# Sliding attention: where a gate block, the second queries' turning and the embedding products stand between its units

## The edit

The list of steps is changed and nothing else. Each gate block but the first is used one place later than before, so that the last two move: block 6 goes behind the first seven attention steps, block 7 between the turning and the value product of the third unit. The turning of the second queries goes to the fifth unit. The first four embedding products leave the units and stand with the other four behind the output blocks; the splitting of their input goes behind the last unit.

```diff
-    out += [("qn", 0), ("gate", 0)] + ro[0] + [("gate", 1)] + [("q", 0, b) for b in range(4)]
-    out += [("qn", 1), ("gate", 2)] + ro[1] + [("gate", 3), ("kT",)] + [("q", 1, b) for b in range(4)]
-    out += [("qn", 2), ("gate", 4)] + ro[2][:2] + [("gate", 5), ("qT", 0)] + ro[2][2:]
+    out += [("qn", 0), ("gate", 0)] + ro[0] + [("q", 0, b) for b in range(4)]
+    out += [("qn", 1), ("gate", 1)] + ro[1] + [("gate", 2), ("kT",)] + [("q", 1, b) for b in range(4)]
+    out += [("qn", 2), ("gate", 3)] + ro[2][:2] + [("gate", 4), ("qT", 0)] + ro[2][2:]
...
-    out += [("gate", 6)] + swa[:7] + [("gate", 7), ("qT", 1)]
-    between = {3 + m: [("pp", 1, m)] for m in range(4)} | {10 + m: [("ao", 0, m)] for m in range(6)}
-    body = filled(swa[7:], "a", units, between) + [("ao", 0, 6), ("ao", 0, 7)]
-    k = body.index(("aV", *units[1])) + 1
-    out += body[:k] + [("psp", 1), ("half",)] + body[k:]
+    out += [("gate", 5)] + swa[:7] + [("gate", 6)]
+    between = {2: [("gate", 7)], 4: [("qT", 1)]} | {10 + m: [("ao", 0, m)] for m in range(6)}
+    body = filled(swa[7:], "a", units, between) + [("psp", 1), ("ao", 0, 6), ("ao", 0, 7)]
+    k = body.index(("aV", *units[5])) + 1
+    out += body[:k] + [("half",)] + body[k:]
...
-    out += gated(1, 3, 4)
+    out += gated(1, 3, 0)
```

## The computation

```python
def swa_layer(h, k, v, positions, norm_w, in_w, q_norm_w, sinks, out_w):
    u = rms_norm(h, norm_w)
    q, gate = jnp.split(u @ in_w, 2, axis=-1)
    q = rope(rms_norm(q.reshape(b, s, ATT_HEADS, HEAD_DIM), q_norm_w), positions)
    o = swa_sink_attention(q, k, v, sinks)   # 16 heads of 64, blocks of 128 queries
    return (o * jax.nn.silu(gate)) @ out_w   # 1024 x 1024

def per_layer_embedding(h, p_i, norm_w, gate_w, proj_w):
    g = jax.nn.sigmoid((rms_norm(h, norm_w) @ gate_w).astype(jnp.float32))
    return (g * (p_i @ proj_w).astype(jnp.float32)).astype(h.dtype)
...
h = h + swa_layer(...)
h = h + per_layer_embedding(h, p[i], ...)
```

## Where the time went without the edit

| what | value |
|---|---|
| time, median of 3 runs | 1432.68 us (1432.66 to 1433.53) |
| the profiled execution's own time | 1434.12 us |
| its span | 1431.9 us |
| TensorE busy | 1386.2 us (97%) |
| VectorE, ScalarE, GpSimd busy | 838.8, 652.8, 537.0 us |
| TensorE busy in 600 to 620, 620 to 640, 640 to 660 us | 16.32, 19.30, 18.72 us of 20 |
| TensorE busy in each 20 us from 660 to 740 us | 20.00 us |

### Profiler output for the unedited kernel

One profiled execution on the slowest core, in us unless ns is written; L12 is line 12 of the kernel. 1 busy time (PEld: TensorE's weight loads), 2 busy tenths in 40 slices (PEclk: granted clock), 3 DMA queues, 4 the chain that ended last, 5 costly groups with the idle time before them and its releaser, 6 DMA issues.

```text
span 1431.9 us, 18136 instructions
## 1 busy us (share of the span) xinstructions
PE 1386.2 (97%) x6768; PEld 1095.0 (76%) x6768; DVE 838.8 (59%) x1435; ACT 652.8 (46%) x1108; POOL 537.0 (38%) x288
## 2 busy tenths in 40 slices
PE   8999999999999999989999999999999999999997
PEld 6777878777778878757888887675667888888886
DVE  5576464757567744784676322357756655544754
ACT  6644524535455543684555312335555323223553
POOL 2543554634320034465000333325354555555200
PEclk9999999999999999999999999989999999999998
DMA  5222212222233222211223342131002333333331
GB/s 185 89 74 60 89 60 88 74 59 74 73 90 89 88 88 89 60 60 40 94 88 118 103 132 74 31 103 31 16 28 79 101 90 102 98 94 103 104 89 59
DMA packets 33078, 116.82 MB, mean 82 GB/s; under 512 B 3932, under 2 KB 4316, under 8 KB 32736
## 3 DMA queue, kind: packets, MB, share of 16 engines
q1 hardware_dynamic: 31976, 111.85, 25.5%
q10 hardware_dynamic: 1016, 3.81, 0.8%
HBM read 113.55 MB, written 2.10 MB: 81 GB/s over the span
## 4 chain that ended last, share of the span: by engine, by line
PE 86%; DVE 4%; ACT 4%; issue 2%; POOL 2%; DMA 1%; ACTq 0%; DVEq 0%; POOLq 0%
PE bank L1244 83%; PE bank L1671 1%; PE bank L1514 1%; ACT wsh L847 1%; DMA h<-in_xT 1%; POOL wsl L691 1%; DVE arena L1827 0%; PE bank L1387 0%; POOL arena L749 0%; PE bank L1421 0%; ACT arena L1180 0%; ACT arena L908 0%; DVE arena L2187 0%; DVE arena L2240 0%; POOL arena L756 0%
## 5 line engine op out<-in xcount | busy, mean ns | idle before, releaser
L691 POOL TENSOR_TENSOR wsl<-ring,wsh 128x1024 fp32r<-128x1024 f32 x145 | 352.3, 2430 | 575.4 <-ACT wsh L847 575.3
L847 ACT ACTIVATE wsh<-ring 128x1024 fp32r<-128x1024 f32 x199 | 210.6, 1058 | 505.0 <-PE bank L1244 482.5
L1244 PE MATMUL bank<-parts1h,wsh 128*128 128x512 f32 x728 | 292.2, 401 | 8.6 <-DVE parts1l L1752 2.7
L1244 PE MATMUL bank<-parts0h,wsh 128*128 128x512 f32 x704 | 282.4, 401 | 3.8 <-issue 1.3
L1244 PE MATMUL bank<-parts1l,wsh 128*128 128x512 f32 x728 | 285.2, 392 | 0.0
L1244 PE MATMUL bank<-parts1h,wsl 128*128 128x512 f32 x728 | 285.1, 392 | 0.0
L1244 PE MATMUL bank<-parts0h,wsl 128*128 128x512 f32 x704 | 274.6, 390 | 0.0
L1244 PE MATMUL bank<-parts0l,wsh 128*128 128x512 f32 x704 | 274.4, 390 | 0.0
L1244 PEld LDWEIGHTS bank<-parts1h,wsh 128*128 128x128 f32 x728 | 137.7, 189 | 44.8 <-issue 4.7
L1244 PE MATMUL bank<-arena 128*64 128x128 f32 (+9 forms) x964 | 152.2, 380 | 11.4 <-DVE arena L2240 3.7
L1244 PEld LDWEIGHTS bank<-parts0h,wsh 128*128 128x128 f32 x704 | 132.3, 188 | 38.4 <-issue 6.8
(11 more groups left out here) (305 smaller groups left out, 1840.1 us busy)
## 6 DMA issues: line engine op xcount, KB each, us to landing
ring<-in_wstream SPq DMA_DIRECT2D x206, 512.0 KB, 3.6
arena<-in_alibi ACTq DMA_DIRECT2D x2, 1024.0 KB, 5.0
outT<-arena SPq DMA_DIRECT2D x8, 256.0 KB, 2.8
h<-in_xT SPq DMA_DIRECT2D x2, 256.0 KB, 5.7
h<-in_xT ACTq DMA_DIRECT2D x2, 256.0 KB, 6.5
h<-in_xT SPq DMA_DIRECT2D x1, 512.0 KB, 8.5
h<-in_xT ACTq DMA_DIRECT2D x1, 512.0 KB, 9.7
arena<-in_cmpb ACTq DMA_DIRECT2D x1, 496.0 KB
```

The source lines that it names most:

```text
L691: return nc.gpsimd.tensor_tensor(dst, src, hi.bitcast(F32), ALU.subtract)
L847: nc.scalar.activation(wsh[n % NSET][:, :], src, ACT.Copy).then_inc(*done("high", ("high", L)))
L1244: return nc.tensor.matmul(*args, **kw)
```

## A guess before measuring

TensorE, busy for almost all of the span, was taken to bound the sliding attention. Terms of 0.8 + 1 + 2 = 3.8 us slower led to a forecast of 1436.3 us, range 1432.0 to 1439.5 us.

## Measured

The kernel needs nearly the same time, 0.28% more.

The changed kernel took 1437.10 us, median of 11 runs (1435.28 to 1439.68), against 1432.86 us for the kernel before, also 11 runs: a ratio of 1.0028, 95% interval 1.0020 to 1.0036, or about 4.2 us slower. The profiled execution of the changed kernel, 1435.28 us with a span of 1433.2 us, is the shortest of its 11, and that of the kernel before, 1434.12 us, lies above its median, so the two spans (1431.9 and 1433.2 us) show less of the loss than the medians do. What follows therefore goes by distances inside the attention, not by the spans.

The account below looks back on a forecast made before the run.

Parts of the forecast that it names:

- The size of what could be won: TensorE's waits in the sliding attention, around the first units and before units 7 to 9: at most about 5 us.
- The first queries wait for their banks: One gate block less ahead: first queries reach their banks before VectorE frees the key and value banks, about 0.8 us lost.
- The two table loads: Block 6's silu amid exponentials: two loads, 2.56 us, on ScalarE before the third unit's exponentials; net about 1 us lost.
- The units without filler: Units 3 to 9, only the turning between them: softmax chain and four ScalarE copies hold TensorE up, about 2 us lost.
- The other side: The 5.5 us gate block lets softmax run ahead, later units never starve: ends near 1430.5 us; no separate chance given.
- More products in front of the embedding's sum of squares win nothing: After the output blocks: the sum of squares shows no wait that more embedding products could fill; no gain there.

## Review

### Why the time rose, and where the prediction missed

The time rose by 0.28%, from 1432.86 to 1437.10 us, where 1436.3 us had been forecast, in a range of 1432.0 to 1439.5 us, from a sum of 3.8 us (the forecast time itself is 3.6 us above the 1432.68 us then known). The main cause is that the change moves a silu between exponentials. Only the last gate block is computed with a tanh; when block 6 took its place behind the first exponentials, ScalarE had to load a table for its silu and another for the exponentials behind it, 1.28 us each. With block 6 done by tanh and all else as changed, 1.0028 fell to 1.0008 of the kernel before; with the last block done by silu and all else as before (and without the two instructions that finish its tanh), the time rose to 1.0026. By distances in the traces, from the start of the first gate block to the twelfth unit's turning, the change lost 4.98 us, and 4.40 us of it came back with block 6 done by tanh. The Trainium skill, ScalarE: Activation LUTs, "Table sets: the hidden batching unit", lists tanh in the set of exp, and the traces agree: in the kernel before, the last block's tanh began at 602.37 us and the exponentials at 605.23 us, with no load at either.

- **The size of what could be won: not contradicted, as a bound.** The forecast had at most 5 us of TensorE's waits to win around the units. With the loads taken out and the embedding products put back the moved gate block won 2.1 us by distance, up to the third unit's value product; as much was lost ahead of the first unit and behind the third, and the kernel came level, at 0.9997.
- **The first queries wait for their banks, 0.8 us: right.** With one gate block less in front of them they waited 0.83 us for VectorE to read the keys out of the banks. It is the larger part of the 1.1 us lost before the first unit's turning.
- **The two table loads: mechanism right, size wrong.** The forecast set the loads against the query copies that leave ScalarE and the wait that the moved gate block fills, had the third unit's turning 9.3 us after the gate block's end, and counted 1 us lost. The turning came 9.63 us after it (594.77 to 604.40 us), close, but the stretch from the first unit's turning to the third's value product lost 2.3 us. Of the 1.3 us that were missing, 0.3 us lie ahead of the turning and 1.0 us behind it, and there the term had left out TensorE's clock: after waits of 2.16, 1.57 and 1.25 us it was granted 0.57 on average from 604 to 608 us, and the transposes there took 1.97 us for 1.09 us. Taking the loads out gave back 4.42 us from the first unit's turning to the fourth's, 2.86 us ahead of the third unit's turning and 1.56 us behind it; without them the stretch up to the third unit's value product was 2.1 us shorter than in the kernel before. This is the term that was mis-sized.
- **The units without filler, 2 us: slightly high, and only in part for lack of filler.** By distances 1.6 us were lost between the third unit's value product and the twelfth unit's turning. Waits there rose from 1.96 to 3.66 us. The first two, 0.46 and 0.65 us, lie behind the copies of the second queries, whose delay the forecast had named. Putting the four embedding products back took 1.1 us of waiting away, but gave back only 0.6 us by distance and moved the ratio only from 1.0028 to 1.0022, which the intervals don't separate. The other 1.0 us stayed, with waits of 1.12 us for those copies and 1.42 us ahead of the tenth unit's value product.
- **The other side, a gate block that lets the softmax run ahead so that no unit starves: half true.** The third, fourth and fifth unit didn't wait at all behind the gate block; its lead was used up at the sixth.
- **More products in front of the embedding's sum of squares win nothing: right.** From 680 to 740 us TensorE had no idle time before, and the same products only moved there.

That the sum, 3.8 us, came near the measured 4.2 us is in part luck. The steps measured by distance are 1.1, 2.3 and 1.6 us for 0.8, 1 and 2 us, so the clock's part was missing and the units' term a little too large; and the distances add up to 5.0 us, the medians to 4.2 us.

What stays open is the exact size of the loads: 4.4 us by distances, 2.9 us by the ratios with the embedding products moved and 3.5 us with them back. A difference of two such ratios is uncertain by about 1.7 us (an estimate from the intervals), so the measures don't contradict each other. The lower clock also falls elsewhere, and differently from run to run: the trace before has 0.96 from 760 to 800 us, the changed one 1.00, the one with block 6's tanh 0.96 again; from 1080 to 1120 us they have 1.00, 1.00 and 0.91. So the spans of the changed kernel and of the one with block 6's tanh are alike, 1433.2 and 1433.3 us, for all that was won around the units; whether the clock elsewhere hangs on the loads isn't shown.

### What to carry to other kernels

When steps are reordered, look at which function each one calls on ScalarE, and not only at what it waits for: a step that used to stand among its own kind may be the one that separates two runs of another table. A special form written for one place (here the tanh of the last block) belongs to the place and not to the block: each block that comes to stand among the exponentials needs it. (No run here gave block 6 the whole form; the run that gave it a tanh left out the multiplication and the halving that complete it.) Price a new wait ahead of dense matmuls with the clock after it, too.
